# Sums of squares on VectorE, one more pair of ring slots, and a later load of the rotary key's weights

## The edit

ScalarE still squares each part of `x`, now counting each contraction tile. A new stage `sq_sum` of VectorE adds each squared tile (128 x 768) into `sq_acc`, two per part, 16 in all. The eight `sq` jobs and their drains are gone, and the job `rms` multiplies `sq_acc` by ones. One more pair of slots joins the ring at transfer 87, once the six `ckv` rows are fixed. The rotary key's weights are loaded ahead of transfer 5 instead of 3, and split at a later step. Two buffers move to make room.

```diff
-for _g, _m in X_BEFORE.items():
-    JOB_STEP["sq", _m] = 2 * _g + 6
-JOB_STEP["rms", 0] = JOB_STEP["sq", ROUNDS - 1] + 6
+JOB_STEP["rms", 0] = 2 * max(X_BEFORE) + 12
...
 for _g, _m in X_BEFORE.items():
     plan(2 * _g + 2, "x", _m)
+    for _k in range(2):
+        plan(max(2 * _g + 4, JOB0 + 2) + 2 * _k, "sq_sum", 2 * _m + _k)
...
-plan(AT["ksv", 0, 0] + 1, "kpe_w")
+plan(AT["ckv", 0, 0] + 2, "kpe_w")
...
-GROW = {109: (118.75, "scores"), 110: (206.5, "scores"), ...}
+GROW = {87: (90.75, "fixed"), 109: (118.75, "scores"), 110: (206.5, "scores"), ...}
...
-        mT = at("mT", 83.25, [OWN, D])
+        mT = at("mT", 81.25, [OWN, D])
-        sq_rows = at("sq_rows", 93.75, [P, SQ])
-        sq_sel = at("sq_sel", 95.25, [P, 2, P])
-        e_gate = at("e_gate", 93.75, [P, 4 * OWN])
+        sq_acc = at("sq_acc", 93.75, [P, TOK])
+        e_gate = at("e_gate", 113.5, [P, 4 * OWN])
...
-                if g == 3:
+                if g == 5:
                     sp.dma_start(kpe_raw[:, :, :], ins["w_kpe"]).then_inc(kpe_in, 16)
...
-                if m == "sq":
-                    pe.wait_ge(squared, i + 1)
-                    pe.wait_ge(const_made, 1)
-                    for p in range(4):
-                        ins_ = mm(ps[32 * p:32 * p + 32, b, 0:SQ], ones[:, 0:32], sq[:, p // 2, p % 2 * SQ:p % 2 * SQ + SQ], start=True, stop=True)
-                    ins_.then_inc(kv_full, 1)
-                    return
-                if m == "rms":
-                    pe.wait_ge(kv_out, JOB_NO["sq", ROUNDS - 1] + 1)
-                    pe.wait_ge(sq_sel_made, 4)
-                    mm(ps[:, b, 0:SQ], sq_sel[:, 0, :], sq_rows[:, :], start=True, stop=True)
-                    mm(ps[:, b, SQ:N], sq_sel[:, 1, :], sq_rows[:, 0:N - SQ], start=True, stop=True)
-                    mm(ps[:, b + 1, 0:CTX], sq_sel[:, 1, :], sq_rows[:, N - SQ:SQ], start=True, stop=True)
+                if m == "rms":
+                    pe.wait_ge(sq_summed, KT)
+                    pe.wait_ge(const_made, 1)
+                    mm(two_banks(b)[:, 0:N], ones[:, :], sq_acc[:, 0:N], start=True, stop=True)
+                    mm(two_banks(b)[:, N:TOK], ones[:, :], sq_acc[:, N:TOK], start=True, stop=True)
...
                     elif stage == "x":
                         act.wait_ge(x_in[i], 16)
                         if i:
-                            act.wait_ge(kv_full, JOB_NO["sq", i - 1] + 1)
-                        act.activation(sq[:, 0, :], x[:, 2 * i, 0:TOK], ACT.Square)
+                            act.wait_ge(sq_summed, 2 * i)
+                        act.activation(sq[:, 0, :], x[:, 2 * i, 0:TOK], ACT.Square).then_inc(squared, 1)
...
+                    elif stage == "sq_sum":
+                        dve.wait_ge(squared, i + 1)
+                        if i:
+                            dve.wait_ge(sq_summed, i)
+                            tt(sq_acc[:, :], sq[:, i % 2, :], sq_acc[:, :], ALU.add).then_inc(sq_summed, 1)
+                        else:
+                            dve.tensor_copy(sq_acc[:, :], sq[:, 0, :]).then_inc(sq_summed, 1)
...
-                        elif m == "sq":
-                            src = ps[:, job_banks(i), 0:SQ]
-                            if j:
-                                dve.wait_ge(kv_out, JOB_NO["sq", j - 1] + 1)
-                                tt(sq_rows[:, :], src, sq_rows[:, :], ALU.add).then_inc(kv_out, 1)
-                            else:
-                                dve.tensor_copy(sq_rows[:, :], src).then_inc(kv_out, 1)
```

More of the change, by code:

```diff
@@ L36 @@
 UNIT = 1024
-SQ = TOK // 2
 PAIRS = HEADS // 2
@@ L269 @@
 RAWS, WS, HS = 12, 4, 3
-GROW = {109: (118.75, "scores"), 110: (206.5, "scores"), 120: (151.5, "values"), 121: (159.5, "values"), 122: (167.5, "values"), 129: (182.5, "out"), 130: (190.5, "out"), 131: (198.5, "out")}
+GROW = {87: (90.75, "fixed"), 109: (118.75, "scores"), 110: (206.5, "scores"), 120: (151.5, "values"), 121: (159.5, "values"), 122: (167.5, "values"), 129: (182.5, "out"), 130: (190.5, "out"), 131: (198.5, "out")}
 SLOTS = RAWS // 2 + len(GROW)
@@ L434, in build @@
         const_made, silu_exp, silu_made, silu_ready = sems("const_made silu_exp silu_made silu_ready")
-        squared, sq_sel_made, x_root, x_rstd, scale_ready, own_ready = sems("squared sq_sel_made x_root x_rstd scale_ready own_ready")
+        squared, sq_summed, x_root, x_rstd, scale_ready, own_ready = sems("squared sq_summed x_root x_rstd scale_ready own_ready")
         row_ready, col_ready, col_out, shift_in, h_hi, h_lo = sems("row_ready col_ready col_out shift_in h_hi h_lo")
@@ L532, in load @@
                 elif g in GROW:
-                    sp.wait_ge(*{"scores": (mla_s, PAIRS), "values": (mla_lat, RT), "out": (tb_full, TB_NO["mla_out", 0] + 1)}[GROW[g][1]])
+                    sp.wait_ge(*{"fixed": (ckv_fixed, KB_MLA), "scores": (mla_s, PAIRS), "values": (mla_lat, RT), "out": (tb_full, TB_NO["mla_out", 0] + 1)}[GROW[g][1]])
                 dst = raw[:, 2 * s:2 * s + 2, :] if s < RAWS // 2 else raw_more[s - RAWS // 2][:, :, :]
@@ L631, in job @@
                     pe.wait_ge(kv_out, j - 1)
-                if m == "sq":
-                    pe.wait_ge(squared, i + 1)
+                if m == "rms":
+                    pe.wait_ge(sq_summed, KT)
                     pe.wait_ge(const_made, 1)
-                    for p in range(4):
-                        ins_ = mm(ps[32 * p:32 * p + 32, b, 0:SQ], ones[:, 0:32], sq[:, p // 2, p % 2 * SQ:p % 2 * SQ + SQ], start=True, stop=True)
-                    ins_.then_inc(kv_full, 1)
-                    return
-                if m == "rms":
-                    pe.wait_ge(kv_out, JOB_NO["sq", ROUNDS - 1] + 1)
-                    pe.wait_ge(sq_sel_made, 4)
-                    mm(ps[:, b, 0:SQ], sq_sel[:, 0, :], sq_rows[:, :], start=True, stop=True)
-                    mm(ps[:, b, SQ:N], sq_sel[:, 1, :], sq_rows[:, 0:N - SQ], start=True, stop=True)
-                    mm(ps[:, b + 1, 0:CTX], sq_sel[:, 1, :], sq_rows[:, N - SQ:SQ], start=True, stop=True)
+                    mm(two_banks(b)[:, 0:N], ones[:, :], sq_acc[:, 0:N], start=True, stop=True)
+                    mm(two_banks(b)[:, N:TOK], ones[:, :], sq_acc[:, N:TOK], start=True, stop=True)
                     for t in range(KB_MLA):
-                        ins_ = mm(ps[:, b + 1, CTX + t:CTX + t + 1], sq_rows[:, t % 3 * P:t % 3 * P + P], sq_sel[:, t // 3, 0:1], start=True, stop=True)
+                        ins_ = mm(two_banks(b)[:, TOK + t:TOK + t + 1], sq_acc[:, t * P:t * P + P], ones[:, 0:1], start=True, stop=True)
                     ins_.then_inc(kv_full, 1)
@@ L1162, in _ @@
                         edge(ts(sink8, sink8, 1.0 / SWA_SCALE, None, ALU.mult))
[L1164 to L1168, removed]
                         n = edge(dve.memset(sel[:, :, :, :].rearrange("p h v n -> p (h v n)"), 0.0))
```

## The computation

```python
def _rmsnorm(x, g):
    xf = x.astype(jnp.float32)
    y = xf * lax.rsqrt(jnp.mean(xf * xf, axis=-1, keepdims=True) + EPS)
    return (y * g.astype(jnp.float32)).astype(x.dtype)

h   = _rmsnorm(x, norm_g) * (1 + scale) + shift          # x: 512 x 2048
h_c = _rmsnorm(ctx, norm_g) * (1 + scale_c) + shift_c    # ctx: 256 x 2048
z = h @ w_in + b_in                                      # w_in: 2048 x 8768
c_q, c_kv, k_pe, gate_a, q_s, k_s, v_s, gate_b, mg_a, mg_b = jnp.split(z, offsets, axis=-1)
# latent attention (8 heads, all keys) and windowed attention (16 heads, 4 key groups), then
y = sigmoid(mg_a) * ((a * silu(gate_a)) @ w_ba) + sigmoid(mg_b) * ((b * silu(gate_b)) @ w_bb)
out = _rmsnorm(x + gate * (y @ w_o), final_g)
```

## Where the time went without the edit

| | before |
|---|---|
| time, median of 3 runs | 569.12 us (568.76 to 569.51) |
| profiled execution, its own time | 564.76 us |
| span in the profile, slowest core | 563.2 us (all cores 558.2 to 563.2) |
| mean granted clock of the cores | 0.992 to 0.998 |
| busy: TensorE / VectorE / ScalarE / GpSimd | 493.9 / 272.3 / 141.8 / 20.8 us |
| moved by DMA | 174.72 MB, mean 310 GB/s |
| chain that ended last | PE 65%, DMA 16%, SPq 6%, DVE 5%, issue 4%, ACT 3% |
| SyncE waiting for a stream unit's use (L531) | 340.3 us in 201 waits |

### One profiled run, no edit

The page is one execution under the profiler, slowest core; times in us unless marked ns, Lnnn a source line. Parts: engine busy times, 40 slices in busy tenths (PEclk is TensorE's granted clock), DMA queues, the critical chain, the costliest instruction groups (busy, mean ns, idle before and its releaser), DMA issues.

```text
span 563.2 us, 9367 instructions; the slowest of 8 cores (558.2 to 563.2 us)
## 1 busy us (share of the span) xinstructions
PE 493.9 (88%) x3238; PEld 287.9 (51%) x3238; DVE 272.3 (48%) x479; ACT 141.8 (25%) x259; POOL 20.8 (4%) x20
## 2 busy tenths in 40 slices
PE   1579999999999999999989896899999999776563
PEld 0246666676767676544444352366636653224342
DVE  1054454636483777367576757444371317562101
ACT  1143230404232221223336574222240100001001
POOL 0021010101011010000000000000000000000000
PEclk9999999999999999999989999999999999999998
DMA  7999999999999998987899999998999999999991
GB/s 204 330 339 333 346 328 318 321 297 327 341 337 337 345 315 248 313 283 258 263 308 296 308 299 311 347 337 282 307 329 339 344 328 342 341 335 346 336 326 64
DMA packets 26028, 174.72 MB, mean 310 GB/s; under 512 B 3136, under 2 KB 3584, under 8 KB 6400
## 3 DMA queue, kind: packets, MB, share of 16 engines
q1 hardware_dynamic: 24064, 166.65, 89.5%
q10 hardware_dynamic: 1920, 7.47, 4.3%
HBM read 173.59 MB, written 0.52 MB: 309 GB/s over the span
## 4 chain that ended last, share of the span: by engine, by line
PE 65%; DMA 16%; SPq 6%; DVE 5%; issue 4%; ACT 3%; POOL 0%; DVEq 0%; ACTq 0%; POOLq 0%
PE ps L620 14%; PE ps L677 13%; PE ps L666 10%; DMA raw_more<-in_stream 10%; PE ps L582 8%; DMA raw<-in_stream 6%; SPq L535 6%; PE ps L740 3%; PE ps L729 3%; PE ps L672 2%; PE ps L754 2%; PE ps L832 1%; PE ps L852 1%; PE ps L637 1%; DVE small L1136 1%
## 5 line engine op out<-in xcount | busy, mean ns | idle before, releaser
L620 PE MATMUL ps<-raw,own 128*64 128x512 f32 x448 | 110.6, 611 | 4.1 <-DMA raw<-in_stream 2.0
L582 PE MATMUL ps<-raw,small 128*2 128x256 f32 x768 | 57.0, 401 | 17.2 <-DMA raw<-in_stream 17.2
L677 PE MATMUL ps<-w,hi 128*128 128x512 f32 x192 | 62.5, 407 | 0.2 <-issue 0.2
L666 PE MATMUL ps<-hi,w 128*128 128x290 f32 x256 | 57.2, 315 | 4.6 <-POOL w L563 4.0
L666 PEld LDWEIGHTS ps<-hi,w 128*128 128x128 f32 x256 | 41.5, 193 | 21.1 <-issue 21.1
L620 PEld LDWEIGHTS ps<-raw,own 128*64 128x64 f32 x448 | 27.3, 136 | 46.4 <-issue 43.8
L921 ACT COPY ada_rows<-ps 128x256 f32<-128x256 f32 x24 | 8.9, 373 | 147.5 <-PE ps L582 147.5
L677 PEld LDWEIGHTS ps<-w,hi 128*128 128x128 f32 x192 | 34.2, 188 | 17.7 <-issue 11.4
L666 PE MATMUL ps<-lo,w 128*128 128x290 f32 x128 | 38.5, 301 | 0.0
L677 PE MATMUL ps<-w,lo 128*128 128x512 f32 x96 | 37.7, 393 | 0.0
L1251 DVE TENSOR_TENSOR ckv<-ps,ckv 128x1024 f32<-128x1024 f32 x21 | 25.6, 1221 | 21.8 <-PE ps L677 21.6
(11 more groups left out here) (270 smaller groups left out, 731.9 us busy)
## 6 DMA issues: line engine op xcount, KB each, us to landing
raw<-in_stream SPq DMA_DIRECT2D x128, 1024.0 KB, 12.6
raw_more<-in_stream SPq DMA_DIRECT2D x23, 1024.0 KB, 29.9
x<-in_x SPq DMA_DIRECT2D x8, 772.0 KB, 14.0
w_uk<-in_w_uk ACTq DMA_DIRECT2D x1, 2048.0 KB, 15.6
w_uv<-in_w_uv ACTq DMA_DIRECT2D x1, 2048.0 KB, 15.2
bias_bc<-in_bias_bc ACTq DMA_DIRECT2D x15, 128.0 KB, 7.8
blob<-in_blob SPq DMA_DIRECT2D x1, 640.0 KB, 14.4
kpe_raw<-in_w_kpe SPq DMA_DIRECT2D x1, 512.0 KB, 15.7
```

The costliest lines, as they stand in the source:

```text
L582: ins_ = mm(ps[32 * k:32 * k + 2, bank, 0:MC], silu_c[:, 4 * a + k, :], unit(u)[:, k * MC:k * MC + MC], start=a == 0, stop=a == 3)
L620: ins_ = mm(ps[row:row + OWN, bank, :], tokens[:, k, :], unit(u)[:, k % 2 * N:k % 2 * N + N], start=k < 2, stop=k >= 2 * UNITS_OF[kind, c] ...
L666: ins_ = mm(ps[:, b + half, 0:HALF], wk[:, w_part, col:col + P], h[x_part][:, rows], start=kk == 0 and n == 0, stop=kk == 1 and n == 2)
L677: ins_ = mm(ps[:, b + t, :], h[x_part][:, rows], wk[:, w_part, kk * N:kk * N + N], start=kk == 0 and n == 0, stop=kk == 1 and n == 2)
```

## Measured

Run time went down by 1.3%.

| | before | changed |
|---|---|---|
| time, median of all runs | 569.32 us (4 runs) | 562.21 us (560.90 to 563.20, 4 runs) |
| time, median of the runs compared | 569.12 us (568.76 to 569.51, 3 runs) | 561.96 us (560.90 to 562.45, 3 runs) |
| ratio | | 0.9874, 95% interval 0.9840 to 0.9908 |
| profiled execution, its own time | 564.76 us | 561.96 us |
| span, slowest core | 563.2 us | 560.4 us |

The change makes the kernel 1.26% faster, 7.2 us. Executions that took clearly longer than the fastest of the same kernel, most of them with a lowered clock on one die of four cores, are left out of ratios and intervals; where that leaves only one to three, the undisturbed dies are compared too.

What follows compares the result with a forecast made beforehand. The prediction took TensorE and the DMA engines to be full together from 180 to 200 us. It summed 7.4 - 1 + 1, about 7 us, to 562.3 us, with 557.5 to 567.5 us as the range.

Steps and rivals of the forecast that it cites:

- 7.4 us off TensorE's path: Before 200 us, removing the 64 matmuls of ones by squares was to free 7.4 us of TensorE.
- The DMA's idle 12.6 us has room for it.: Between 200 and 300 us, loads issued earlier were to fill DMA idle time of 12.6 us in all.
- TensorE starves later: From 334.68 us on, a 17.92 us transfer in the chain of waits was taken to show TensorE starving.
- 1 us of TensorE waiting for late drains: Added VectorE work, net 11 us on an engine about half busy, was to cost TensorE 1 us.
- the rival in which each VectorE operation delays TensorE by its whole length: Each of 16 adds delays a drain or split TensorE awaits by 0.96 us: 8 us slower, 577 us; chance of slower 0.06.
- The size of an addition: On VectorE, each of the 16 added operations was estimated at 0.96 us, from an add of 772 columns.
- The slots for 1 us: Extra pair of slots, free near 320 us, was to absorb 1 us of the 2.8 us DMA idle at 380 to 420 us.
- The later load for nothing: Loading the rotary key's weights later was to bring the first stream pairs forward by little; counted as nothing.

Runs made afterwards that it cites:

- the changed kernel's second profile: The changed kernel as it is, run again on another chip: 556.37 us, where the kernel before took 562.45 to 563.39 us.

## Afterwards

### Why the time came out as forecast, and the account behind it did not

The main cause of the measured 7.2 us (569.12 to 561.96 us) is three gains of like size that add, not the one large gain that was forecast. Alone, on a chip where the kernel before took 563.47 us, the sums on VectorE gave 0.39%, the extra pair of slots 0.36% and the later load of the rotary key's weights 0.37%, together 1.12%, or 6.3 us; the whole change measured 1.26% with an interval of 0.92 to 1.60%. On the mean of the cores they gave 3.1, 2.6 and 1.8 us, and on another chip slots and load together gave 4.3 us and the whole change 7.5 us.

- **The prediction took 7.4 us off TensorE's path. This step failed.** The change removed 64 matmuls with 7.4 us of busy time, but moving the sums alone gave 2.2 us (3.1 us on the mean of the cores). Three things ate the rest. The busy time overlaps the next matmuls: in the kernel before one group of these matmuls starts at 162.98 us, is shown busy for 0.85 us, and the next unit's matmuls start at 163.65 us, 0.67 us later. Six groups lie in the stretch where TensorE hardly rests, from the ninth to the 49th result that VectorE drains; 6 x 0.67 = 4.0 us, and 4.0 us is what a core without new waits saved there (134.7 instead of 138.7 us). The first group lay ahead of a wait that grew from 4.0 to 5.2 us without it, and soon after it ScalarE waited 11.8 us for VectorE's second sum, with a row copy that TensorE needs queued behind. And TensorE then caught up with the stream: a core that had waited for no transfer between 60 and 200 us waited 2.8 us, and kept 0.8 us of the 4.0. In a profile of the whole change at the full clock two cores waited 3.0 and 3.1 us, their granted clock then was 0.5 (1.2 GHz) for 3.4 us, and they kept nothing: 139.4 us for the same stretch. The slowest core sets the time.
- **"The DMA's idle 12.6 us has room for it." This was the wrong test.** That idle time lies behind 200 us; the catch comes mostly between 150 and 176 us, and from 140 to 180 us the DMA engines are at a share of 1.00 to 1.01 on every core of the kernel before. With the whole change at the full clock on all cores the idle time from 200 to 300 us was some 13 us on the mean of the cores, as before the change; in the first profile of the changed kernel the four cores at the full clock used some 3 us of it, the others none.
- **"TensorE starves later", read from a piece of 17.92 us in the chain of waits.** That is a transfer's time from issue to landing, not idle time of TensorE, which was busy 12.8 of these 17.9 us and waited for stream data only 3.1 us in all between 300 and 420 us.
- **1 us of TensorE waiting for late drains, and the rival in which each VectorE operation delays TensorE by its whole length (577 us).** Late drains cost nothing in the long stretch. With eight groups of matmuls put back as mere TensorE time into the changed kernel, the stretch from the ninth to the 49th drain took 138.5 us, against 138.7 us in the kernel before: 16 more operations on a half-busy VectorE delayed nothing there. The 1 us has about the size of what was lost, but by another path: some 1.2 us ahead of the ninth drain, where ScalarE waits for VectorE's second sum. The size of an addition was right, 0.96 us forecast and 0.99 us measured. The Trainium skill, "VectorE: DVE Perf Modes", section on the TRN2 errata, gives (N+151)/0.96 ns for an fp32 add of two tensors, from which I estimate 957 ns for 768 columns; the trace agrees within 1% (median 949 ns on core 7 with the sums alone).
- **The slots for 1 us.** The mechanism was right, the size too small: 2.0 us with the slots alone. The stream runs one transfer further ahead from 325 us on (transfer 108 was issued 6.5 us earlier), the DMA share from 380 to 420 us rose from 0.93 to 0.95, and from 330 us on, where TensorE waits for one transfer after another, it waited 20.8 instead of 25.9 us.
- **The later load for nothing. This step failed too.** Made alone, it gave 2.1 us. TensorE starves for the fourth stream pair, and half a megabyte ahead of it is 1.6 us of transfer: that pair landed at 21.7 instead of 23.3 us, the first key job was drained 1.6 us earlier, and behind it TensorE has almost no slack until 200 us, so 1.4 us were still there at the 49th drain.

So 6.4 + 1 + 0 us was summed (7.4 us, rounded to 7 and forecast as 6.8 us below the 569.12 us before) and about 2.2 + 2.0 + 2.1 us measured: the errors cancelled, and the time came out by luck.

What stays open: how much of the first comparison hangs on the granted clock. In the changed kernel's first profile the four cores at 1.00 waited 1.8 to 3.7 us for the stream between 60 and 200 us, and the four at about 0.93 (1.00 and 0.81 in turn) waited for none; at the lower clock more of TensorE's time should count. That was not measured. The clock of the timed runs before is not on record either: they took 569 us, while the same kernel took 563.4 to 563.5 us on the two chips of the single changes, where its clock was about 0.99.

### What to carry to other kernels

Where an engine and the transfers that feed it are both at full share, the busy time taken off the engine counts only until it catches up with the data, and this lead, not idle DMA time further on, is the number to look for; it differs by core. Here a small load ahead of the first transfers that the main engine waits for cost its whole transfer time, as no slack followed. Count a matmul group by the start of the next one, not by its busy time, and test a sum of several parts part by part, since a right total proves none of them.

### What the runs showed of the hardware

- The granted clock on one die of the changed kernel went between 1.00 and 0.81 of 2.4 GHz between 40 and 171 us, the stretches at 0.81 lasting 4 to 12 us (mean 0.93 on core 2 from 60 to 180 us), while the other die stayed at 0.99 to 1.00; the matmuls of 512 columns took 422 ns on the mean on core 2 and 407 ns on core 6. The Trainium skill, "TensorE: Matmul & The Clock Gate", Part 1 on the HAM clock gate, tells of a third state at 13/16 of the clock, which a peak-current limit gives the whole die and holds while the load lasts. The level agrees with the 0.81 here, and in this execution all four cores of the die had it. That it is held does not agree, as it came and went; and with slots and load alone only the cores 0 and 1 had it, from 302 to 462 us.
- A granted clock of 0.5 (1.2 GHz) for 3.4 us followed TensorE's waits of 3.0 and 3.1 us for the stream at 151 to 154 us (cores 0 and 4 of the changed kernel's second profile).
- From 60 to 180 us the eight cores of the kernel before ran at 327 to 334 GB/s each, with the 16 DMA engines at a share of 0.99 to 1.00. With the sums on VectorE alone, single cores still fell up to 3.2 us behind others on the same stream within 140 us (137.9 against 134.7 us).
